# Hybrid SSD trunk on eight cores: the x tiles of blocks 0 to 2 turned on VectorE and by DMA

## What was changed

In blocks 0 to 2 an x tile is no longer transposed by TensorE. VectorE transposes it in 32x32 blocks (`turn`); when the four tiles of a group are done, 16 DMAs of 64 KB inside SBUF (`turn_out`) take each block of 32 partitions to the partitions of its tokens (`xp`). VectorE scales there (`xdd_scale`), and the two parts are made as before. The channels of a group then stand in another order, which the write of the state undoes. B tiles, and all of block 3, stay on TensorE. The state matmuls of a group stand two units later in the order (one in the last group).

```diff
@@ make_schedule
-            due[i + 2, "tr"] = [("cb", g) if t == "C" else ("tr", b, g, t)]
-            if b < LAST:
-                due[i + 2, "parts"] = [("bt_parts", b, g) if t == "B" else ("xdd_parts", b, g, t)]
+            if b == LAST or t == "B":
+                due[i + 2, "tr"] = [("cb", g) if t == "C" else ("tr", b, g, t)]
+            if b < LAST and t == "B":
+                due.setdefault((i + 2, "parts"), []).append(("bt_parts", b, g))
+            elif b < LAST:
+                due[i + 1, "turn"] = [("turn", b, g, t)]
                 if t == GT - 1:
-                    due[i + 4, "group state"] = [("state_mm", b, g, t), ("state", b, g)]
+                    due[i + 7, "turn_out"] = [("turn_out", b, g)]
+                    for n in range(2):
+                        pair = (2 * n, 2 * n + 1)
+                        due.setdefault((i + 3 + n, "parts"), []).extend(
+                            [("xdd_scale", b, g, a) for a in pair] + [("xdd_parts", b, g, a) for a in pair])
+                    last_group = (b, g) == (LAST - 1, GROUPS - 1)
+                    due[i + (5 if last_group else 6), "group state"] = [("state_mm", b, g, t), ("state", b, g)]
...
@@ SyncE
+                elif kind == "turn_out":
+                    b, g = args
+                    sp.wait_ge(turned.sem, turned.at(b, g, GT - 1))
+                    if group_before(b, g, 1):
+                        sp.wait_ge(state_psum.sem, state_psum.at(*group_before(b, g, 1), GT - 1))
+                    for a in range(BLOCKS_IN):
+                        for r in range(BLOCKS_IN):
+                            src = xt[strip(a)].rearrange("p (c r) t i -> p c r (t i)", r=BLOCKS_IN)
+                            sp.dma_start(xp[strip(r), :, chunk(a)], src[:, :, r]).then_inc(turn_in[a].sem, 16)
...
@@ ScalarE, xdd_parts
-                    act.wait_ge(xdd_full.sem, xdd_full.at(b, g, t))
+                    act.wait_ge(xdd_scaled.sem, xdd_scaled.at(b, g, a))
...
-                    act.activation(xdd_hi[:, :, chunk(t)], by_chunk(xdd[X_TRS.index(args) % 2]), ACT.Copy)\
+                    act.activation(xdd_hi[:, :, chunk(a)], xp[:, :, chunk(a)], ACT.Copy)\
...
@@ VectorE
+                elif kind == "turn":
+                    b, g, t = args
+                    dve.wait_ge(silu_done.sem, silu_done.at(b, g, t))
+                    if t == 0 and group_before(b, g, 1):
+                        for arrived in turn_in:
+                            dve.wait_ge(arrived.sem, arrived.at(*group_before(b, g, 1)))
+                    dve.transpose(xt[:, :, t], conv_dst(b, g, t)[:].rearrange("p (n i) -> p n i", i=STRIP))\
+                        .then_inc(turned.sem, 1)
+                elif kind == "xdd_scale":
+                    b, g, a = args
+                    part = by_turn(xp[:, :, chunk(a)])
+                    of = w_tok[b % 2][:, :, g * HG:(g + 1) * HG].rearrange("p c (t h) -> p c t h", h=HT)
+                    weight = of[:, :, :, a * STRIP // HD].unsqueeze(3).to_broadcast([P, NC, GT, STRIP])
+                    dve.wait_ge(turn_in[a].sem, turn_in[a].at(b, g))
+                    dve.tensor_tensor(part, part, weight, ALU.mult).then_inc(xdd_scaled.sem, 1)
...
@@ VectorE, state of blocks 0 to 2
+                        into = st.rearrange("p (t a i) -> p a t i", a=BLOCKS_IN, i=STRIP)
+                        add = add.rearrange("p (a t i) -> p a t i", a=BLOCKS_IN, i=STRIP)
...
@@ TensorE, state_mm
-                    pe.wait_ge(xdd_lo_done.sem, xdd_lo_done.at(b, g, t))
+                    pe.wait_ge(xdd_lo_done.sem, xdd_lo_done.at(b, g, BLOCKS_IN - 1))
```

More of the change, by code:

```diff
@@ L76 @@
 STRIP = 32
+TURNS = T // STRIP
+BLOCKS_IN = P // STRIP
 STATE_BANK = (4, 5)
@@ L216, in make_schedule @@
             order.append((consumer[slot[0]],) + slot[1:])
+        order += due.get((i, "turn_out"), []) + due.get((i, "turn"), [])
         order += due.get((i, "parts"), []) + due.get((i, "state"), []) + after.get(slot, [])
@@ L362, in build @@
         c_ch = [sb(f"c_ch{s}", [P, OWN]) for s in range(2)]
+        bt_at = base[0]
         bt = [sb(f"bt{s}", [P, T]) for s in range(2)]
@@ L371, in build @@
         p_lo = sb("p_lo", [P, PLE // P, OWN], F32R, at=xdd_at + 2 * KB)
+        xt = sb("xt", [P, TURNS, GT, STRIP], at=bt_at)
+        assert base[0] - bt_at >= 8 * KB
         own_at = base[0]
@@ L377, in build @@
         yt = sb("yt", [P, GC])
-        cbs = [sb(f"cbs{s}", [P, OC, P]) for s in range(2)]
+        base[0] += 2 * KB
         xdd_hi = sb("xdd_hi", [P, NC, GC], F32R, at=own_at)
         xdd_lo = sb("xdd_lo", [P, NC, GC], F32R, at=own_at + 8 * KB)
+        xp = sb("xp", [P, NC, GC], at=own_at + 8 * KB)
         assert base[0] - own_at >= 16 * KB
         late_at = base[0]
+        cbs = [sb(f"cbs{s}", [P, OC, P], at=late_at + (6 + s) * KB) for s in range(2)]
         y_out = sb("y_out", [P, OC, DM])
@@ L479, in build @@
         x_in = [sig(f"x_in{c}", BLOCKS, 16) for c in range(NC)]
+        turn_in = [sig(f"turn_in{a}", stages("turn_out"), 16 * BLOCKS_IN) for a in range(BLOCKS_IN)]
         acs_out = semaphore("acs_out")
@@ L542, in build @@
         conv_done = sig("conv_done", CONVS)
+        turned = sig("turned", stages("turn"))
+        xdd_scaled = sig("xdd_scaled", stages("xdd_scale"))
         xdd_full = sig("xdd_full", [s for s in stages("tr") if s[2] != "B"])
@@ L637, in chunk, with strip, by_turn @@
             return slice(c * P, (c + 1) * P)
+        def strip(n):
+            return slice(n * STRIP, (n + 1) * STRIP)
+        def by_turn(ap):
+            return ap.rearrange("p c (t i) -> p c t i", i=STRIP)
         def reader(stage):
@@ L884, in _ @@
                         if before >= 0 and CONVS[before][2] != "C":
-                            act.wait_ge(tr_psum.sem, tr_psum.at(*CONVS[before]))
+                            done = tr_psum if CONVS[before][0] == LAST or CONVS[before][2] == "B" else turned
+                            act.wait_ge(done.sem, done.at(*CONVS[before]))
                             if CONVS[before][2] == "B" and CONVS[before][0] == LAST:
@@ L903, in _ @@
                 elif kind == "xdd_parts":
-                    b, g, t = args
-                    act.wait_ge(xdd_full.sem, xdd_full.at(b, g, t))
-                    if t == 0 and group_before(b, g, 1):
+                    b, g, a = args
+                    act.wait_ge(xdd_scaled.sem, xdd_scaled.at(b, g, a))
+                    if a == 0 and group_before(b, g, 1):
                         act.wait_ge(state_psum.sem, state_psum.at(*group_before(b, g, 1), GT - 1))
-                    act.activation(xdd_hi[:, :, chunk(t)], by_chunk(xdd[X_TRS.index(args) % 2]), ACT.Copy)\
+                    act.activation(xdd_hi[:, :, chunk(a)], xp[:, :, chunk(a)], ACT.Copy)\
                         .then_inc(xdd_hi_done.sem, 1)
@@ L912, in _ @@
                     act.wait_ge(tr_psum.sem, tr_psum.at(b, g, t))
+                    if g == 0:
+                        for arrived in turn_in:
+                            act.wait_ge(arrived.sem, arrived.at(LAST - 1, GROUPS - 1))
                     if g >= 2:
@@ L1197, in _ @@
                     if n >= 2:
[L1198 to L1208, removed]
+                        dve.wait_ge(state_psum.sem, state_psum.at(*X_TRS[n - 2]))
@@ new lines, in _ @@
+                    nw = NC - 1
+                    if g and t == 0:
+                        dve.wait_ge(y_diag_psum.sem, y_diag_psum.at(g - 1, OC - 1))
+                    cols = chunk(t)
+                    for c in range(OC):
+                        ps = src[:, PC + c]
+                        dve.tensor_tensor(heads(xdt[:, c, cols]), ps, per_head(tok_dt[:, c, hh], HD), ALU.mult)
+                        dve.tensor_tensor(heads(xsk[:, c, cols]), ps, per_head(dskip[:, hh], HD), ALU.mult)
@@ L1218, in _ @@
                 elif kind == "xdd_parts":
[L1219 to L1222, removed]
+                    b, g, a = args
+                    dve.wait_ge(xdd_hi_done.sem, xdd_hi_done.at(b, g, a))
+                    dve.tensor_tensor(xdd_lo[:, :, chunk(a)], xp[:, :, chunk(a)],
+                                      xdd_hi[:, :, chunk(a)].bitcast(F32), ALU.subtract).then_inc(xdd_lo_done.sem, 1)
                 elif kind == "state":
@@ L1229, in _ @@
                     st = state[:, g]
+                    into, add = st, add[:]
+                    if b < LAST:
+                        into = st.rearrange("p (t a i) -> p a t i", a=BLOCKS_IN, i=STRIP)
+                        add = add.rearrange("p (a t i) -> p a t i", a=BLOCKS_IN, i=STRIP)
                     if b == 0:
-                        dve.tensor_copy(st, add[:]).then_inc(state_new.sem, 1)
+                        dve.tensor_copy(into, add).then_inc(state_new.sem, 1)
                     else:
@@ L1234, in _ @@
                                                ALU.mult))
-                        dve.tensor_tensor(st, st, add[:], ALU.add).then_inc(state_new.sem, 1)
```

(1 more changed line is left out.)

## The program it belongs to

```python
xbc = silu(causal_depthwise_conv(xbc, conv_w, conv_b))
x_ssm, b_ssm, c_ssm = split(xbc)                 # 2048, 512, 512 channels
a_cs = cumsum(dt * a_neg, axis=chunk)
xdt = x_ssm * dt
decay_to_end = exp(a_cs[-1:] - a_cs)
states = einsum("bclgn,bclgep->bcgepn", b, xdt * decay_to_end)
chunk_decay = exp(a_cs[-1])
h = h * chunk_decay + states                     # scan over the chunks
```

## Baseline

| | |
|---|---|
| median time | 867.67 us |
| profiled execution | 867.9 us, span of its slowest core 866.1 us (all cores 862.3 to 866.1) |
| TensorE busy | 842.0 us, 97% |
| VectorE / ScalarE / GpSimd busy | 622.9 us (72%) / 508.9 us (59%) / 295.0 us (34%) |
| granted TensorE clock | 0.994 to 0.997 of full speed |
| chain that ended last | TensorE 82%, VectorE 8%, ScalarE 4%, issue 2%, DMA 2% |
| TensorE transposes (L1588), all blocks | 320, 48.1 us busy |
| DMA | 157.19 MB, 50,898 packets; the main queue's packets took 57.5% of the 16 engines' span |
| loads of m, 512 KB each, in 512 B packets | 9.8 us from issue to landing; 0.43 to 1.56 us to issue one |
| stretch 425 to 455 us, with four loads of m | 5,363 packets, main queue 71.6% of the 16 engines |
| weight loads w_again / w_lo, 512 KB | 4.9 / 6.1 us to landing |

### Its profile

How to read it: one execution, slowest core, us unless ns; L and a number is a source line. 1 busy time by engine, 2 the same in 40 slices (tenths; PEclk the granted TensorE clock), 3 DMA queues, 4 the chain that set the end, 5 groups by cost and what they waited for, 6 DMA issues and landing times.

```text
span 866.1 us, 13720 instructions; the slowest of 8 cores (862.3 to 866.1 us)
## 1 busy us (share of the span) xinstructions
PE 842.0 (97%) x5122; PEld 721.0 (83%) x5122; DVE 622.9 (72%) x1118; ACT 508.9 (59%) x754; POOL 295.0 (34%) x350
## 2 busy tenths in 40 slices
PE   5999999999999999999999999999999999999996
PEld 4778878888887888887887889888898989999884
DVE  4868998656977756987759748847964847756565
ACT  6586665775655776656655565646365535455464
POOL 2737881000320000220136418824960896000001
PEclk9999999999999999999999999999999999999999
DMA  8776557777555787554573763682465345675652
GB/s 271 225 235 182 159 164 227 222 250 208 156 147 161 199 284 186 159 161 137 143 203 110 220 179 100 174 286 88 129 220 177 120 147 170 180 250 191 192 172 73
DMA packets 50898, 157.19 MB, mean 181 GB/s; under 512 B 4848, under 2 KB 13456, under 8 KB 50832
## 3 DMA queue, kind: packets, MB, share of 16 engines
q1 hardware_dynamic: 48480, 148.94, 57.5%
q10 hardware_dynamic: 2352, 7.37, 2.7%
HBM read 144.72 MB, written 11.57 MB: 180 GB/s over the span
## 4 chain that ended last, share of the span: by engine, by line
PE 82%; DVE 8%; ACT 4%; issue 2%; DMA 2%; SPq 0%; ACTq 0%; DVEq 0%
PE bank L1423 25%; PE bank L1425 24%; PE bank L1424 24%; PE bank L1588 3%; DVE conv_out L1182 2%; DMA w_again<-in_units 1%; DMA xin<-in_x 1%; DVE m L1252 1%; PE bank L1622 1%; PE bank L1651 1%; PE bank L1535 1%; PE bank L1640 1%; ACT conv_out L889 1%; ACT L895 1%; ACT cbuf L888 1%
## 5 line engine op out<-in xcount | busy, mean ns | idle before, releaser
L1423 PE MATMUL bank<-h_hi,w_hi 128*128 128x512 f32 (+2 forms) x920 | 336.1, 365 | 2.2 <-ACT zps L960 1.8
L1425 PE MATMUL bank<-h_hi,w_lo 128*128 128x512 f32 (+2 forms) x920 | 329.5, 358 | 0.0
L1424 PE MATMUL bank<-h_lo,w_hi 128*128 128x512 f32 (+2 forms) x920 | 328.7, 357 | 0.0
L753 POOL TENSOR_TENSOR w_lo<-w_raw,w_hi 128x256 fp32r<-128x256 f32 x288 | 247.4, 892 | 205.0 <-ACT w_hi L799 204.9
L1423 PEld LDWEIGHTS bank<-h_hi,w_hi 128*128 128x128 f32 x920 | 174.3, 190 | 28.3 <-ACT zps L960 2.0
L1425 PEld LDWEIGHTS bank<-h_hi,w_lo 128*128 128x128 f32 x920 | 174.2, 189 | 25.7
L1424 PEld LDWEIGHTS bank<-h_lo,w_hi 128*128 128x128 f32 x920 | 174.6, 190 | 22.6
L1182 DVE SCALAR_TENSOR_TENSOR conv_out<-cbuf,par,conv_out 128x512 f32<-128x512 f32 x160 | 128.5, 803 | 69.6 <-ACT conv_out L889 64.2
L799 ACT ACTIVATE w_hi<-w_raw 128x1024 fp32r<-128x1024 f32 x114 | 119.8, 1056 | 63.6 <-DMA w_raw<-in_units 59.4
L762 POOL TENSOR_TENSOR h_lo<-xch,h_hi 128x256 fp32r<-128x256 f32 x48 | 42.2, 899 | 236.4 <-ACT h_hi L834 236.4
L895 ACT ACTIVATE conv_out<-conv_out,par 128x512 f32<-128x512 f32 x80 | 57.7, 722 | 91.1 <-DVE conv_out L1186 90.8
(11 more groups left out here) (236 smaller groups left out, 1247.1 us busy)
## 6 DMA issues: line engine op xcount, KB each, us to landing
w_raw<-in_units SPq DMA_DIRECT2D x114, 512.0 KB, 3.7
w_again<-in_units SPq DMA_DIRECT2D x60, 512.0 KB, 4.9
w_lo<-lo_scratch SPq DMA_DIRECT2D x60, 512.0 KB, 6.1
lo_scratch<-w_lo SPq DMA_DIRECT2D x20, 512.0 KB, 6.0
xch<-in_x_channels SPq DMA_DIRECT2D x12, 512.0 KB, 7.7
xrows<-in_x ACTq DMA_DIRECT2D x12, 512.0 KB, 7.6
m<-acs_scratch SPq DMA_DIRECT2D x8, 512.0 KB, 9.8
xin<-in_x SPq DMA_DIRECT2D x4, 512.0 KB, 7.6
```

Source lines behind the costliest of these rows:

```text
L753: last = pool.tensor_tensor(w_lo[s][:, part], w_raw[s][:, part], w_hi[s][:, part].bitcast(F32), ALU.subtract)
L1423: pe.matmul(dst, lh, rh, start=start, stop=False)
L1424: pe.matmul(dst, lh, rl, start=False, stop=False)
L1425: return pe.matmul(dst, ll, rh, start=False, stop=stop)
```

## Timing with the edit

Slower: a run takes 8.5% more time than it did.

The changed kernel is slower: 1.0847 times the kernel before, 95% interval 1.0789 to 1.0906. It took 939.3 and 943.4 us, against 867.7 us before.

What follows compares the result with a forecast made beforehand. The prediction took TensorE to bound blocks 0 to 2: 867.7 us, less 21 for the transposes, plus 11 (10 in block 0, 1 for late transfers), about 858 us, between 845 and 872.

Steps and rivals of the forecast that it cites:

- TensorE sets the pace, and a tile's transposes cost it 0.44 us, 21 us in all: Blocks 0 to 2: taking 48 groups of four x transposes off TensorE saves 0.44 us each, 21.1 us, all on the path.
- The bytes of the transfers fit the DMA engines: SBUF transfers: 2,048 packets of 512 B take about 5 us of the 16 engines per group of some 30 us.
- The latency should nearly fit; 1 us was charged for late transfers: Transfers have about two units (11 us) before VectorE wants the first half; 1 us charged for late ones outside block 0.
- the other side: Transfers queue behind weights; in-order VectorE and ScalarE wait some 4 us per group; about 885 us, chance of slower 0.20.
- Block 0 would lose about 10 us: Full VectorE in block 0: 1.75 us per x tile, about 20 us added, half absorbed; 10 us of new TensorE waits.

## Looking back

### Why the prediction was wrong

The prediction was 858 us, between 845 and 872, with 0.74 for faster; the kernel took 939 to 943 us. The main cause is that the x tiles' way to the state became a chain through four queues that run in order, and it arrives later than the places at which its consumers stand in line. SyncE needs 0.6 us to issue each of the 16 transfers of a group, 10.25 us in a row where a transfer then lands in 2; and VectorE, ScalarE and TensorE each stop at the next step of that chain while other work waits behind it. With the consumers moved behind their data in all groups but the last, and 4 issues in place of 16, the same transposes, 512 B packets and bytes took 878 us (that kernel leaves the blocks on their partitions and so does not compute the state). So 63 of the 73 us went with the issues and the order together.

1. **TensorE sets the pace, and a tile's transposes cost it 0.44 us, 21 us in all.** The kernel before bears this out: it was busy for all 130 us from 150 to 280 us. In the changed kernel the gain can't be seen: TensorE's busy time rose by 8.9 us (842.0 to 850.9) although 192 transposes had gone, because it also contains matmuls at the lower clock. In the kernel with 4 issues and the moved consumers it was 827.8 us, 14.2 less than before, at a clock still a little lower (0.981 to 0.988).
2. **The bytes of the transfers fit the DMA engines.** This held. The main queue's share of the 16 engines stayed near 57% of the span (57.5 before, 56.3 after), by which the new packets took about 2.5 us of the engines per group, an estimate, and not the 5 of the prediction. In single stretches the share rose, from 0.57 to 0.80 between 340 and 400 us, and the weights loaded again landed in 5.7 us, not 4.9; but ScalarE's waits for weights stayed at 69.5 us in all (70.4 before). A 64 KB transfer landed in 2.2 us. The Trainium skill, "SBUF — State Buffer", section "The DMA setup-cost knee", says each transfer has a roughly fixed cost of about 2 us, mostly completion, with a smaller setup part of some hundred ns. The trace fits this: 2.2 us to landing, and 0.60 us of SyncE's time to issue. The part that mattered here is the smaller, since it is paid 16 times in a row while the completions overlap.
3. **The latency should nearly fit; 1 us was charged for late transfers.** This is the step that failed. It had no term for SyncE's time for 16 issues, although a load in 512 B packets took 0.43 to 1.56 us to issue in the kernel before, and it counted to VectorE's need of the first half. But the transpose of the next group's first tile stands ahead of that and waits for all 16, as there is one buffer xt for the transposed tiles. Putting the scaling and the splitting ahead of that transpose, with nothing else changed, gave 901 us; 4 transfers of the same packets gave 911; cutting the 16 into 32 gave 1,056. So the number of issues and the order are both parts of it, and neither repair alone is enough.
4. **VectorE and ScalarE run in order** was named only for the other side, at 4 us per group and 885 us. The kind of loss was right and its size was not. The place at which ScalarE splits the scaled tile in high and low parts was not looked at. The scaling used to stand ahead of a unit's convolution in VectorE's order and now stands behind it, while ScalarE wants the result right after it has handed that unit over: with 4 transfers and nothing else changed it stood still for 3.7 us even where no transfer was waited for, and its waits for the scaling came to 104 us in all. Moving only that split one unit later moved the wait to TensorE's state matmuls (77.4 us) and made it 957 us. With the 16 transfers, the scaling ahead of the transpose and both the split and the state matmuls later, the time was 899 us, hardly below the 901 of the first of these three moves alone. No kernel had the 4 transfers with that first move alone, so how much of the way from 911 to 878 us is due to ScalarE's place is not shown.
5. **Block 0 would lose about 10 us because VectorE is full there, at 1.2 us for a transpose and 0.55 for the scaling of a tile.** The transpose's size was wrong: it took 0.70 us in block 0 too. And in the changed kernel VectorE was less busy there than before (66.0 of the 90 us from 60 to 150, against 81.0), so its load is not what made the 73 us. Adding the 48 transposes alone to the kernel before cost about 1 us (cores took 864.2 to 866.4 us against 862.3 to 866.1), but VectorE's busy time in those 90 us rose only to 83.3, and the scaling from SBUF was not among it. With the 4 issues and the moved consumers the scaling took 1.09 us there and the subtraction for the low part 1.22, and TensorE stood still for 11.2 of those 90 us; three waits there, for the low part of the next block's input on GpSimd (5.3 us), for the parts (3.8) and for ScalarE's copy (2.1), add up to it. That is the size of the charge, but whether it comes from VectorE's load or from the longer chain was not tried.
6. **The clock was left out of the sum.** TensorE went from 0.994 to 0.997 of its clock to 0.957 to 0.962. After a wait of 3.4 us its matmuls start 0.43 us apart instead of 0.23, at the lower of its two levels, 1.2 GHz, for 5.7 us. The Trainium skill, "TensorE: Matmul & The Clock Gate", Part 1, says that the default state is throttled and activity releases the throttle; this stretch agrees. In the balance of the span, idle time rose by 62.6 us (24.1 to 86.7) and busy time by 8.9. If the transposes' 21 us were saved, the lower level cost about 8.9 + 21 = 30 us, an estimate from these two numbers.

What stays open is the last 10 us of the kernel with both repairs, and the 21 it should have gained. Its idle time is 49.0 us, 24.9 above that of the kernel before; 11.2 of these lie between 60 and 150 us, in block 0, and 7.8 between 420 and 520, around the hand-over to block 3. What each of them comes from was not tried.

### What to carry to other kernels

Before work is moved off the engine that sets the pace, write down the whole new path as times, one engine's queue at a time. That includes the issuing engine, whose cost here went by the number of transfers (16 times 0.6 us per group) and hardly by their bytes (0.65 us for four times the bytes). Then check, for each in-order engine, what stands directly ahead of and behind every new wait; a stage that moves from ahead of another to behind it can cost more than the work it carries: putting two stages back ahead of one transpose gave back 40 us. When one consumer is moved later, the next one in the chain has to move too: moving the split without the state matmuls made each of three kernels slower, by 15 to 39 us.

### What the runs showed of the hardware that was not expected

- A transfer inside SBUF of 128 packets of 512 B takes 0.60 us to issue on SyncE's queue (median of 192), one of 32 KB with half the packets takes the same 0.60 us (597 ns, median of 384), and one of 256 KB with four times the packets takes 0.65 (648 ns, median of 48). The first lands 2.2 us after its issue in the median (2.0 to 8.1 us), the last 5.2 us (2.7 to 9.3).
- A VectorE transpose of 128x512 float32 in 32x32 blocks takes 0.70 us (695 to 712 ns over 48), hardly more than the 0.68 of a scaling of that size, and it took the same in block 0 while GpSimd worked.
- VectorE's subtraction for the low part, which reads two tiles in SBUF, took 1.22 us in block 0 before and 0.69 in the changed kernel in the same stretch, where GpSimd stood still nearly all the while that it ran. In the kernel with 4 issues and the moved consumers it ran beside GpSimd's work and took 1.22 again. GpSimd's work alone does not decide it: with the 48 transposes added to the kernel before, such a subtraction right behind a transpose took 0.64 us at 94.6 us, while GpSimd worked from 92.8 to 96.6. What does is not shown.
